# Down projections of sixteen experts: half of the contraction in three reduced-precision passes, half in full precision

**Profile.** The page is one execution under the profiler, slowest core; times in us unless marked ns, Lnnn a source line. Parts: engine busy times, 40 slices in busy tenths (PEclk is TensorE's granted clock), DMA queues, the critical chain, the costliest instruction groups (busy, mean ns, idle before and its releaser), DMA issues.

```text
span 799.3 us, 10437 instructions
## 1 busy us (share of the span) xinstructions
PE 697.2 (87%) x3586; PEld 508.2 (64%) x3586; DVE 466.8 (58%) x782; ACT 353.6 (44%) x521; POOL 296.1 (37%) x408
## 2 busy tenths in 40 slices
PE   1997899988999997879999999999858999999940
PEld 1874677776676766667788787455556777666620
DVE  2797844785756557655454246221666777766617
ACT  6435668653666541212324531021145666655403
POOL 2391936443777778805500200000142333323000
PEclk9898999999999998979999999999978999999985
DMA  7330231202110222133223595001449999999436
GB/s 228 90 105 27 79 80 27 54 27 80 53 52 27 80 80 78 44 90 83 73 73 92 175 337 205 0 27 53 134 123 341 369 338 312 344 324 352 145 125 257
DMA packets 113825, 111.56 MB, mean 140 GB/s; under 512 B 15707, under 2 KB 101879, under 8 KB 113720
## 3 DMA queue, kind: packets, MB, share of 16 engines
q1 hardware_dynamic: 106944, 100.15, 39.8%
q0 software_dynamic: 6288, 10.31, 3.9%
q10 hardware_dynamic: 552, 0.56, 0.2%
HBM read 104.49 MB, written 12.66 MB: 147 GB/s over the span
## 4 chain that ended last, share of the span: by engine, by line
PE 72%; DVE 12%; ACT 5%; SPq 3%; issue 3%; DMA 3%; ACTq 1%; POOLq 0%; DVEq 0%
PE big L846 13%; PE big L848 12%; PE big L847 12%; PE big L1106 7%; PE big L1187 5%; PE tp L827 4%; PE sc L1164 3%; PE sc L1165 3%; PE sc L1166 3%; PE big L1041 2%; DMA r<-in_moe_w 2%; DVE wl L488 2%; SPq L599 2%; PE big L922 2%; SPq L603 2%
## 5 line engine op out<-in xcount | busy, mean ns | idle before, releaser
L846 PE MATMUL big<-hnh,wh 128*128 128x512 f32 x336 | 136.7, 407 | 3.8 <-DVE wl L488 3.7
L848 PE MATMUL big<-hnh,wl 128*128 128x512 f32 x336 | 133.4, 397 | 0.0
L847 PE MATMUL big<-hnl,wh 128*128 128x512 f32 x336 | 133.0, 396 | 0.0
L488 DVE TENSOR_TENSOR wl<-wraw,wh 128x1024 fp32r<-128x1024 f32 x52 | 70.4, 1361 | 43.9 <-ACT wh L1265 42.8
L1265 ACT ACTIVATE wh<-wraw 128x1024 fp32r<-128x1024 f32 x58 | 60.6, 1052 | 65.7 <-PE big L848 37.5
L846 PEld LDWEIGHTS big<-hnh,wh 128*128 128x128 f32 x336 | 64.5, 192 | 25.4 <-DVE wl L488 6.7
L848 PEld LDWEIGHTS big<-hnh,wl 128*128 128x128 f32 x336 | 64.3, 191 | 14.2
L847 PEld LDWEIGHTS big<-hnl,wh 128*128 128x128 f32 x336 | 64.7, 193 | 12.9
L1187 PE MATMUL big<-r,late 128*128 128x512 f32 x128 | 58.1, 596 | 4.8 <-DMA r<-in_moe_w 3.5
L1164 PE MATMUL sc<-w13h,xgTh 128*128 128x512 f32 x128 | 53.1, 415 | 8.5 <-DVE xgTl L2079 6.0
L1106 PE MATMUL big<-r,mix 128*128 128x512 f32 x128 | 57.8, 597 | 1.8 <-DVE mix L1787 1.5
(11 more groups left out here) (325 smaller groups left out, 1456.5 us busy)
## 6 DMA issues: line engine op xcount, KB each, us to landing
r<-in_moe_w SPq DMA_DIRECT2D x32, 1024.0 KB, 12.8
wraw<-in_w_in SPq DMA_DIRECT2D x38, 512.0 KB, 3.8
h<-in_moe_w SPq DMA_DIRECT2D x8, 1024.0 KB, 12.3
act<-in_moe_w SPq DMA_DIRECT2D x8, 1024.0 KB, 13.0
wraw<-in_w_branch SPq DMA_DIRECT2D x8, 512.0 KB, 3.8
r<-in_w_out SPq DMA_DIRECT2D x8, 512.0 KB, 8.1
r<-in_x SPq DMA_DIRECT2D x4, 512.0 KB, 6.2
wraw<-in_w_in SPq DMA_DIRECT2D x8, 256.0 KB, 3.6
```

Source lines behind the costliest of these rows:

```text
L488: tensor_tensor(wl[:, m % 2, :], wraw[:, m % WR, :], wh[:, m % 2, :].bitcast(f32), SUB).then_inc(lo_done(m)[0], 1)
L846: mmul(bank[:, :], w[0][:, k, :], rhs[0][:, k, :], start=(k == 0), stop=False)
L847: mmul(bank[:, :], w[0][:, k, :], rhs[1][:, k, :], start=False, stop=False)
L848: ins = mmul(bank[:, :], w[1][:, k, :], rhs[0][:, k, :], start=False, stop=(k == ks - 1))
```

**Starting point.**

| | before |
|---|---|
| time, median of 3 runs | 799.77 us (796.97 to 799.94) |
| profiled execution, time | 800.98 us |
| its span | 799.3 us |
| TensorE busy | 697.2 us (87%) |
| VectorE busy | 466.8 us (58%) |
| ScalarE busy | 353.6 us (44%) |
| TensorE's granted clock, 620 to 780 us | 1.00 up to 770 us, then 0.68 |
| busy in 650 to 660 us: TensorE, VectorE, ScalarE | 10.00, 7.45, 6.09 us |
| share of the DMA engines in 650 to 660 us | 1.02, at 332 GB/s |

**Computes.**

```python
for gi in range(N_GROUPS):
    hg = jax.nn.silu(jnp.einsum('td,edf->tef', xt, w1[gi])) * jnp.einsum('td,edf->tef', xt, w3[gi])
    hg = hg.astype(jnp.float32) * combine[:, gi, :, None]
    y = y + jnp.einsum('tef,efd->td', hg, w2[gi].astype(jnp.float32))
```

**Modification.** Of the 256 values that a down projection sums over, the first 128 are now computed in three fp32r passes into the same sum: high hidden times high weights, low hidden times high weights, high hidden times low weights. The other 128 stay in float32. The high parts (`hTh` of 128x128, `w2h` of 128x1024) are written by ScalarE at the end of its step, the low parts (`hTl`, `w2l`) by VectorE at the end of its own; `w2l` takes the place of the raw weights that it is made from. `w2h` has one buffer, the others have two. Per expert, four float32 records of TensorE give way to six fp32r passes of 128x512.

```diff
--- before.py
+++ after.py
@@ -267,7 +267,9 @@
         xrp = sb("xrp", [P, CT * (T + CONV - 1)])
         xc_r = under("xc_r", CT * T)
         xc = sb("xc", [P, CT * T])
+        r1_r = under("r1_r", 6 * SLAB)
         r1 = sb("r1", [P, 6 * SLAB])
+        X_r = under("X_r", 4096)
         X = sb("X", [P, 4 * GP * (NC + 1)])
         U_r = under("U_r", CT * T)
         U = sb("U", [P, G * NC])
@@ -364,7 +366,10 @@
         w2s = [r1[:, (4 + i) * SLAB:(5 + i) * SLAB].rearrange("p (k f) -> p k f", k=2) for i in range(2)]
         sg = late[:, 0:512].rearrange("p (b f) -> p b f", b=2)
         hh = late[:, 512:1024].rearrange("p (b f) -> p b f", b=2)
-        hT = late[:, 1024:1536].rearrange("p (b k s) -> p b k s", b=2, k=2)
+        hT = late[:, 1024:1280].rearrange("p (b s) -> p b s", b=2)
+        hTh, hTl = [late_r[:, a:a + 256].rearrange("p (b s) -> p b s", b=2) for a in (1536, 1792)]
+        w2h = X_r[:, 3072:4096]
+        w2l = [r1_r[:, (4 + i) * SLAB:(4 + i) * SLAB + D] for i in range(2)]
         yb = U[:, :].rearrange("p (b d) -> p b d", b=2)
 
         ssq, rstd = sm[:, 0:4], sm[:, 4:8]
@@ -417,6 +422,7 @@
         mask_ready, n_ready, slots_ready, slot_out = sem("mask_ready"), sem("n_ready"), sem("slots_ready"), sem("slot_out")
         w13_in, w2_in = [sem(f"w13_in{i}") for i in range(4)], [sem(f"w2_in{i}") for i in range(2)]
         w13_hi, w13_lo, w13_used, idx_in, xg_in = sem("w13_hi"), sem("w13_lo"), sem("w13_used"), [sem("idx_in0"), sem("idx_in1")], [sem("xg_in0"), sem("xg_in1")]
+        w2_hi, w2_lo, hT_hi = sem("w2_hi"), sem("w2_lo"), sem("hT_hi")
         xg_zero, wge_ready, chosen_ready, x1_half = sem("xg_zero"), sem("wge_ready"), sem("chosen_ready"), sem("x1_half")
         xg_turned, rows_hi, rows_lo, hid_full, silu_done, hh_ready = sem("xg_turned"), sem("rows_hi"), sem("rows_lo"), sem("hid_full"), sem("silu_done"), sem("hh_ready")
         hT_full, hT_ready, y_full, yb_a, yb_v = sem("hT_full"), sem("hT_ready"), sem("y_full"), sem("yb_a"), sem("yb_v")
@@ -1176,16 +1182,19 @@
 
             def outputs(i, h, second):
                 pe.wait_ge(w2_in[h], (i + (2 - h)) * 8)
+                pe.wait_ge(w2_lo, i + 1)
                 pe.wait_ge(hT_ready, i + 1)
                 if not second:
 
                     pe.wait_ge(yb_a, i - 1)
                     pe.wait_ge(yb_v, i - 1)
-                w = w2s[h]
                 for q in range(2):
-                    for k in range(2):
-                        ins = mmul(banks["big"][2 * h + q][:, :], hT[:, h, k, :], w[:, k, q * 512:(q + 1) * 512],
-                                   start=(k == 0), stop=(k == 1))
+                    cols = slice(q * 512, (q + 1) * 512)
+                    bank = banks["big"][2 * h + q][:, :]
+                    mmul(bank, hTh[:, h, :], w2h[:, cols], start=True, stop=False)
+                    mmul(bank, hTl[:, h, :], w2h[:, cols], start=False, stop=False)
+                    mmul(bank, hTh[:, h, :], w2l[h][:, cols], start=False, stop=False)
+                    ins = mmul(bank, hT[:, h, :], w2s[h][:, 1, cols], start=False, stop=True)
                 ins.then_inc(y_full, 1)
 
             def step(i, h):
@@ -1469,6 +1478,13 @@
                 act_e.wait_ge(rows_out[h], (i - h) * 8)
                 fn(yb[:, h, 0:512], banks["big"][2 * h][:, :], ACT.Copy).then_inc(yb_a, 1)
 
+            def output_parts(i, h):
+
+                act_e.wait_ge(hT_full, i + 1)
+                fn(hTh[:, h, :], banks["sc"][1][:, 0:P], ACT.Copy).then_inc(hT_hi, 1)
+                act_e.wait_ge(w2_in[h], (i + (2 - h)) * 8)
+                fn(w2h, w2s[h][:, 0], ACT.Copy).then_inc(w2_hi, 1)
+
             def x1_turned(u):
 
                 t, h = divmod(u, 2)
@@ -1519,6 +1535,7 @@
                     rows_in(i + 1, 1 - h, first)
                 if not first:
                     rows_done(i - 1, 1 - h)
+                output_parts(i, h)
 
             step(0, 0, True, first=True)
             step(1, 1, True)
@@ -2047,7 +2064,11 @@
 
             def hidden_turned(i, h):
                 dve.wait_ge(hT_full, i + 1)
-                nc.vector.tensor_copy(hT[:, h].rearrange("p k s -> p (k s)"), banks["sc"][1][:, 0:2 * P]).then_inc(hT_ready, 1)
+                dve.wait_ge(hT_hi, i + 1)
+                nc.vector.tensor_copy(hT[:, h, :], banks["sc"][1][:, P:2 * P])
+                tt(hTl[:, h, :], banks["sc"][1][:, 0:P], hTh[:, h, :].bitcast(f32), SUB).then_inc(hT_ready, 1)
+                dve.wait_ge(w2_hi, i + 1)
+                tt(w2l[h], w2s[h][:, 0], w2h.bitcast(f32), SUB).then_inc(w2_lo, 1)
 
             def rows_done(i, h):
                 dve.wait_ge(y_full, i + 1)
```

**Predicted.** The prediction took a loop through ScalarE's wait for down weights as the bound: 32 us over three steps, 10.7 us each. Allowing sooner landings, it took 10.5 us against 10.15 over 13 steps, +4.5 us: 804.5 us, range 796.5 to 813.

**Outcome.** The kernel needs nearly the same time, 0.49% more.

| | before | after |
|---|---|---|
| time, median (20 runs each in the comparison) | 800.08 us | 803.88 us |
| ratio to the kernel before | | 1.0049, 95% interval 1.0029 to 1.0069 |
| span of the profiled execution | 799.3 us | 803.6 us |
| TensorE busy | 697.2 us | 695.7 us |
| VectorE busy | 466.8 us | 483.0 us |

What follows compares the result with a forecast made beforehand.

Steps and rivals of the forecast that it cites:

- the wait named: End of each expert's step: ScalarE's new copy waits for that expert's down weights, standing some 2.5 us or more.
- three classes: Whole kernel's time: 0.17 for faster by over 0.5%, 0.3 for within 0.5%, 0.53 for slower by over 0.5%.
- the mechanism of the prediction: Expert steps: landing, 1.1 and 1.3 us of split, 6.7 us of VectorE's queue, then TensorE; 32 us over three steps.
- Its size: Expert steps: the early wait makes them 10.5 us against a mean of 10.15 us over 13 steps, +4.5 us.
- The saving on TensorE: Down projections: four full-precision passes save about 1.7 us, six new ones cost 1.4 us; 0.35 us a step, about 5.5 us over 16.
- The strongest way to the other side: Expert steps: DMA backlog drains within a few steps, weights come in time, most of 5.5 us stays: 795.5 us; no separate chance.
- The amount of added work: ScalarE and VectorE: prediction said it fits, VectorE from 7.4 to about 9 us of 10; rival blamed it, no chance given.

**Why the time came as predicted, and not for all the reasons given.**

The prediction was 804.5 us, slower by 4.7 us; 803.88 us was measured, 3.8 us more than the 800.08 us of the kernel before, a ratio of 1.0049 (1.0029 to 1.0069). The direction, the wait named and the total held. Two terms did not: one was too large, and one was missing. Of its three classes the prediction had given 0.53 to slower by over 0.5%; 1.0049 lies just inside the one within 0.5%, which had 0.3, and the interval spans the border.

The main cause of the measured loss is that the change puts a split of the down weights on ScalarE and VectorE at a place where it must wait twice: in each step for the load of the weights, and at the last expert for the output ahead of it. Each was tried, as a ratio to the kernel before: with the split of the last expert alone moved ahead the changed kernel stood at 1.0009 (0.9990 to 1.0028) instead of 1.0049, with the half of the weights that is split loaded one expert earlier at 1.0019 (0.9985 to 1.0053), and with both at 0.9994 (0.9973 to 1.0015), so that the loss was gone. Below, the steps are thirteen steps of the experts, from the start of the second group of eight turned blocks of rows, one group a step, to that of the last, and the tail is what follows up to the end of the last copy of an output out of PSUM, each read from one trace a kernel.

- *The early wait.* Before the change TensorE alone asked for the down weights, 16.4 us after their issue (issued at 640.51 us, used from 656.89 us); now ScalarE is ready for them about 10.7 us after it, and they land 13.2 us after their issue in the median of either trace. ScalarE stood 24.0 us for them in all. The kernel before with that wait as its only new line took 803.48 us, ratio 1.0051 (1.0018 to 1.0083): the wait is enough by itself for a loss of this size. In its trace one step alone took 14.36 us, 4.4 us over the usual 10.0 us, where TensorE stood 1.97 us behind this wait and its granted clock then fell to 0.73 (685 to 690 us). Inside the changed kernel, loading that half one expert ahead took the ratio from 1.0049 to 1.0019, a difference that the intervals do not resolve, and the thirteen steps from 136.39 us to 134.13 us. So the mechanism of the prediction was right, landing, split, VectorE's queue, TensorE, and the chain of waits shows it link by link (13.69 us of load, then TensorE at 22.2 us after the issue).

- *Its size was not right.* The prediction set 10.5 us a step against a mean of 10.15 us before, +4.5 us. The kernel after had 10.49 us, as predicted, but the one before had 10.38 us (134.88 us over 13): it lost time itself from about 690 us on, with the DMA engines at a share of 0.99 and 338 GB/s. In this pair of traces the steps cost +1.5 us and not +4.5 us. The mean of before was the term mis-sized; it could have been read from the starts of two steps far apart. The times agree that +4.5 us was too much: once the tail was mended, the changed kernel stood at 1.0009, at most 1.0028 or 2.2 us, and 2.8 us with the 0.6 us by which its tail was then shorter than the one before the change. That is only a bound, and a single trace is a poor measure of 1.5 us: the kernel before with the half loads one expert earlier, and no wait on ScalarE, had 136.18 us in the same thirteen steps at a ratio of 1.0004.

- *The tail was missed.* The last output has no next step to hide its split. The high part has one buffer, and its copy stands behind the output before; TensorE stood 3.17 us instead of 1.28 us, and in this trace it then worked at a granted clock of 0.66, with passes of 0.63 us instead of 0.39 us. The stretch after the last turned rows took 22.17 us instead of 19.50 us, +2.7 us. With this one split moved ahead, into a second buffer, the ratio fell from 1.0049 to 1.0009, and the stretch to 18.93 us. Of these 3.2 us half is the stand (1.60 us instead of 3.17 us) and half the clock: with less to load, where the clock stayed full after the same stand, the tail was 20.52 us. That is the larger of the two returns, and the missing term made up by chance for the overrated steps.

- *The saving on TensorE is real and does not show.* Predicted 0.35 us a step, measured 0.29 us: 126.29 us against 130.09 us for thirteen steps when both kernels loaded half a megabyte less per expert (and so computed another output). With the full loads the rate of the DMA engines takes it. In the kernel before they moved 325 GB/s in the mean of the thirteen steps, which is 3.4 MB a step; at the 338 GB/s of 680 to 740 us that asks for about 10.0 us, an estimate, where TensorE alone would need 9.71 us. And at a share of 0.97 to 1.00 and 326 to 342 GB/s in 680 to 740 us in all these kernels, thirteen steps still take 134.13 us with the early wait removed and 133.56 us with both costs removed (10.3 us each), and the last of these took 798.74 us, 0.9994 (0.9973 to 1.0015) of the kernel before, no measurable gain. The Trainium skill, DMA: Bandwidth & Descriptors, section Where 436 GB/s comes from, puts the HBM side of a NeuronCore at about 358 GB/s and says that it binds for loads from HBM; the 326 to 342 GB/s of these stretches lie just under that, and agree. As a bound it is not sharp here: in 620 to 630 us the kernel before had 374 GB/s, its traffic other than the loads counted in.

- *The strongest way to the other side* was a backlog that drains, so that the weights come in time: 795.5 us. The landings did not come sooner, the median stayed at 13.2 us, and only the maximum fell from 17.0 to 14.1 us. With less to load the median fell to 7.6 us and the time to 794.42 us, so that way was sound, but for a kernel with fewer bytes.

- *The amount of added work* was a rival, and it fails: VectorE was busy 53.6 us in 60 us with the change and less to load, and TensorE had no gap there.

The two traces can be split so: 3.8 us less by TensorE's passes; 3.0 us of it kept back by the DMA rate (the thirteen steps with early loads are only 0.75 us under the 134.88 us of before); 2.3 us for the early wait (136.39 less 134.13); 2.7 us for the tail. The balance is +4.2 us, where the spans differ by 4.3 us. That it comes out proves nothing, as the terms are differences of the same two sums; each is read from one trace a kernel, and single executions scatter by some us. What stays open is the exact share of the early wait inside the changed kernel: the times give 2.4 us (1.0049 against 1.0019) and 1.2 us (1.0009 against 0.9994) in two comparisons, with intervals wider than that. Why and how often the clock falls after a stand is also open. It fell in the last output of the changed kernel and of the one with half of the loads earlier, and in one step each of three others, among them that with the early wait alone; but with less to load TensorE stood the same 3.17 us, and its passes stayed at 0.39 us. How much of the 3.8 us goes with such falls, beside the 1.6 us in the tail of this trace, no run shows.

**What to carry to other kernels.**

When a consumer moves to an earlier engine, compare the new time of need with the time to landing, not only the added work with the engine's idle time: an engine that works in program order carries a late load into everything behind it. Read what a step costs from the starts of steps far apart, since single good steps hide the stretch in which another limit binds, here the DMA rate, which also kept the gain. Look at the last step by itself: what a steady loop hides stands bare there, and one more buffer, with the copy moved ahead in the order of two engines, was worth 3.2 us. The Trainium skill, Perfetto Trace Analysis, section Optimization Strategy, says that a gap that repeats on the engine that should be saturated can mean that buffers are too few; this case agrees in part: between 610 and 775 us TensorE stood nine times, 7.7 us in all, for the low parts of the rows, and with four buffers for the half that is split, loaded one expert ahead, these stands were gone and thirteen steps took 134.13 us instead of 136.39 us. But TensorE then stood 6.5 us for the other half of the weights, and the fall in time, from 1.0049 to 1.0019, is not resolved.

**What the runs showed of the hardware.**

- A product of 128x512 in float32 took two records 0.43 us apart, 0.86 us in all, while one fp32r pass was spaced 0.23 us, so that three passes (0.69 us) save 0.17 us. A whole output, from its first pass to the next work of TensorE, took 3.18 us in the changed kernel (646.71 to 649.89 us) against 3.43 us before (646.89 to 650.32 us), 0.1 us less gain than the spacings give.
- The engine that issues the loads was held up to 7.8 us by one issue in the trace before, with the DMA engines near full. So an issue can start late through no wait of the program's.
- After a stand of 3.2 us TensorE's granted clock fell to 0.66 under the last output in two traces (the changed kernel and the one with early loads), and not in a third with the same stand. In the middle of the stage the mean of 5 us fell to 0.68 to 0.73 in three more, after a stand of 1.97 us in two of them and of 2.13 us in the third, and it did not fall after a stand of 1.97 us in a fourth. While it was low, fp32r passes of 128x512 were spaced 0.43 us instead of 0.23 us, and the steps in which it happened took 13.70 to 14.36 us.
